# Two PSUM banks for the v projections of a tile, one for the state products of the first pass

## What was changed

The first v pair of a tile still writes to bank 5, the second now writes to bank 6, from where ScalarE copies it. The second pair no longer waits for the copy of the first but for the copy of the previous tile's second pair. The transposes, still in bank 5, wait for the copy of the first pair. Bank 6 was one of the two that the state products of c = 0 alternated between; these now all use bank 7, and product k waits until the update of k - 1 has read the bank, where it waited for that of k - 2. Phase A of both c is touched, the state products of c = 1 are not. A wait for bank 6 ahead of the first head-wise norm is changed to match.

```diff
         def vpair(n):
             wv = pe_w("v", l, c)
+            bank = 5 + n // 2 % 2
             for ni in range(2):
                 for kt in range(8):
-                    mm = pe.i.matmul(PS[5][:, ni * 256:(ni + 1) * 256], hTs(kt, (n + ni) * 128, 128), wv[:, kt, :], start=(kt == 0), stop=(kt == 7))
+                    mm = pe.i.matmul(PS[bank][:, ni * 256:(ni + 1) * 256], hTs(kt, (n + ni) * 128, 128), wv[:, kt, :], start=(kt == 0), stop=(kt == 7))
...
             vpair(tt * 4)
             yield
-            pe.wait_ge(s_qe, l, c, "v", tt * 4 + 1)
+            if j == 0:
+                pe.wait_ge(s_la, l, 3, 2)
+            else:
+                p = before(c, tt, 1)
+                pe.wait_ge(s_qe, l, p[0], "v", p[1] * 4 + 3)
             vpair(tt * 4 + 2)
             yield
             if tt >= 1:
-                pe.wait_ge(s_qe, l, c, "v", tt * 4 + 3)
+                pe.wait_ge(s_qe, l, c, "v", tt * 4 + 1)
                 ktrans(tt - 1)
...
-            s_qe.inc(act.on(a.copy(VT[c][:, tt * 1024 + 512:(tt + 1) * 1024], PS[5][:]), s_qm, l, c, "v", tt * 4 + 3), l, c, "v", tt * 4 + 3)
+            s_qe.inc(act.on(a.copy(VT[c][:, tt * 1024 + 512:(tt + 1) * 1024], PS[6][:]), s_qm, l, c, "v", tt * 4 + 3), l, c, "v", tt * 4 + 3)
...
     def st_bank(c, k):
-        return 6 + k % 2 if c == 0 else 7
+        return 7
 
     def pe_st(l, c, k):
         b = st_bank(c, k)
         if c == 0:
-            if k < 2:
-                pe.wait_ge(s_la, l, 3, 2 + k)
+            if k == 0:
+                pe.wait_ge(s_la, l, 3, 3)
             else:
-                pe.wait_ge(s_sv, l, c, "T", k - 2, 1)
+                pe.wait_ge(s_sv, l, c, "T", k - 1, 1)
...
             if c == 0:
                 if i == 0:
-                    pe.wait_ge(s_sv, l, 0, "T", NT - 1, 1)
+                    pe.wait_ge(s_qe, l, 1, "v", NT - 1)
```

## The program it belongs to

```python
def gla_chunked(q, k, v, g, s0):          # g: log decay, per position and key channel
    ...
    b = jnp.cumsum(g, axis=2)             # within a chunk
    b_last = b[:, :, -1]
    ...
    scores = jnp.einsum('bnihd,bnijhd,bnjhd->bnhij', q, decay, k)
    o_intra = jnp.einsum('bnhij,bnjhe->bnihe', scores, v)
    k_to_end = k * jnp.exp(b_last[:, :, None] - b)
    u_chunk = jnp.einsum('bnjhd,bnjhe->bnhde', k_to_end, v)
    a_chunk = jnp.exp(b_last)

    def step(s, inp):
        a_c, u_c = inp
        return a_c[..., None] * s + u_c, s
    s_final, s_start = lax.scan(step, s0, (a_chunk, u_chunk))
    o_inter = jnp.einsum('bnihd,bnhde->bnihe', q * jnp.exp(b), s_start)
    return (o_intra + o_inter), s_final

# in gla_branch: a forward and a backward direction, summed, then a head-wise RMSNorm
o_f, s_f = gla_chunked(q, k, v, log_decay(0), s0[:, 0])
o_b, s_b = gla_chunked(flip(q), flip(k), flip(v), flip(log_decay(1)), s0[:, 1])
```

## The kernel as it stood

| | us |
|---|---|
| median of 3 runs | 1508.62 (1496.33 to 1576.47) |
| profiled execution | 1491.04, its span 1490.0 |
| PE busy | 1113.6 (75%) |
| DVE busy | 967.7 (65%) |
| ACT busy | 662.2 (44%) |

### Its profile

How to read it: one execution, slowest core, us unless ns; L and a number is a source line. 1 busy time by engine, 2 the same in 40 slices (tenths; PEclk the granted TensorE clock), 3 DMA queues, 4 the chain that set the end, 5 groups by cost and what they waited for, 6 DMA issues and landing times.

```text
span 1490.0 us, 20904 instructions; the slowest of 8 cores (1480.0 to 1490.0 us)
## 1 busy us (share of the span) xinstructions
PE 1113.6 (75%) x7551; PEld 625.7 (42%) x7648; DVE 967.7 (65%) x1421; ACT 662.2 (44%) x1116; POOL 119.9 (8%) x175
## 2 busy tenths in 40 slices
PE   0323899258766768999998589729876688999995
PEld 0113854134433554444443475315443463444442
DVE  5977699955555677887568577966444662235556
ACT  2348653345555652333216565445555652222223
POOL 2800000210000011000000000000000000000000
PEclk9756999569997558999999699959988558999998
DMA  9992738991113000566957638601132100259114
GB/s 166 193 139 87 170 94 133 157 160 26 22 26 51 26 20 3 92 92 134 194 117 159 198 79 131 64 19 48 24 43 43 29 11 9 35 112 212 16 57 170
DMA packets 172180, 132.68 MB, mean 89 GB/s; under 512 B 52720, under 2 KB 145456, under 8 KB 171056
## 3 DMA queue, kind: packets, MB, share of 16 engines
q1 hardware_dynamic: 85520, 90.35, 24.8%
q0 software_dynamic: 86560, 41.00, 22.9%
HBM read 132.76 MB, written 39.55 MB: 116 GB/s over the span
## 4 chain that ended last, share of the span: by engine, by line
PE 52%; DVE 25%; ACT 12%; issue 6%; DMA 3%; SPq 0%; another core or an unknown queue 0%; DVEq 0%; ACTq 0%
PE ps L1787 14%; PE ps L1789 7%; PE ps L1850 6%; PE ps L1392 4%; PE ps L1101 4%; PE ps L1385 3%; DVE T L1191 3%; DVE T L1193 3%; ACT hT L790 2%; PE ps L1332 2%; DMA tb_bt<-stg 2%; PE ps L771 2%; DVE T L1192 1%; DVE E L1222 1%; DVE E L1199 1%
## 5 line engine op out<-in xcount | busy, mean ns | idle before, releaser
L1787 PE MATMUL ps<-hT,wbf 128*128 128x512 bf16 x1001 | 243.1, 383 | 12.7 <-DVE yb L1710 9.6
L1805 ACT ACTIVATE sg<-ps 128x512 f32<-128x512 f32 x128 | 76.4, 597 | 243.6 <-PE ps L1789 236.1
L1787 PEld LDWEIGHTS ps<-hT,wbf 128*128 128x128 bf16 x1024 | 99.4, 99 | 129.4 <-issue 17.0
L1850 PE MATMUL ps<-mg,wbf 128*128 128x512 bf16 x503 | 111.3, 379 | 7.2 <-DVE mg L1822 4.7
L1255 PE MATMUL ps<-hT,wbf 128*128 128x512 bf16 x499 | 111.2, 379 | 0.9 <-issue 0.3
L502 POOL DMA_DIRECT2D wbf<-w_in x42 | 37.1, 883 | 758.1 <-PE ps L1789 319.7
L1817 DVE TENSOR_TENSOR mg<-sg,ps 128x512 bf16<-128x512 f32 x64 | 43.9, 686 | 81.2 <-ACT sg L1805 80.1
L1821 DVE TENSOR_TENSOR tAb<-sg,ps 128x512 f32<-128x512 f32 x64 | 44.0, 687 | 67.8 <-ACT sg L1805 67.2
L1101 PE MATMUL ps<-wbf,hT 128*128 128x256 bf16 x512 | 62.1, 284 | 33.7 <-ACT hT L790 33.7
L1850 PEld LDWEIGHTS ps<-mg,wbf 128*128 128x128 bf16 x512 | 49.8, 98 | 68.0 <-issue 8.6
L1255 PEld LDWEIGHTS ps<-hT,wbf 128*128 128x128 bf16 x512 | 49.2, 98 | 59.9 <-issue 1.6
(11 more groups left out here) (257 smaller groups left out, 2173.1 us busy)
## 6 DMA issues: line engine op xcount, KB each, us to landing
wbf<-w_in POOLq DMA_DIRECT2D x32, 512.0 KB, 8.3
wbf<-w_mod POOLq DMA_DIRECT2D x24, 512.0 KB, 23.5
xt<-x SPq DMA_DIRECT2D x4, 2048.0 KB, 46.2
tb_bt<-stg SPq DMA_DIRECT2D x32, 256.0 KB, 3.8
Bt<-tb_bt SPq DMA_DIRECT2D x8, 1024.0 KB, 8.6
GT<-tb_gt SPq DMA_DIRECT2D x16, 512.0 KB, 5.7
xo<-x SPq DMA_DIRECT2D x4, 2048.0 KB, 24.9
xs_scr<-xo SPq DMA_DIRECT2D x4, 2048.0 KB, 9.2
```

Source lines behind the costliest of these rows:

```text
L1787: pe.i.matmul(b1[:], wm[:, kt, oc2 * 128:(oc2 + 1) * 128], hTs(kt, tt * 512, 512), start=(kt == 0), stop=(kt == 7))
L1805: s_ma.inc(act.i.activation(SG[q % 2][:], PS[(q % 2) * 2][:], AF.Sigmoid), l, part, b, oc2, tt)
L1850: mm = pe.i.matmul(PS[q % 6][:], wv[oc // 2][:, kt, (oc % 2) * 128:(oc % 2 + 1) * 128], mg[:, kt * T + tt * 512: kt * T + (tt + 1) * 512], ...
```

## Forecast, written ahead of the run

The first pass was taken as bound by its tile chain, the second by PE, DVE and ACT stepping together. Minus 4.8 plus 17 gave about plus 12 us; 1518 us was expected, range 1500 to 1534.

## Measured

Run time went up by 1.0%.

The kernel became 1.0% slower: ratio 1.010, 95% interval 1.0078 to 1.0123. Its median is 1510.91 us over 20 runs against 1496.42 us over 20 runs of the kernel before. Ratios and intervals are of the fast executions alone, medians are over all. The three times known ahead of the prediction (median 1508.62) held two of the upper ones of these twenty.

The account below looks back on a forecast made before the run.

Parts of the forecast that it names:

- The direction and the sum: Whole kernel: minus 4.8 us in the first passes plus 17 in the second passes, about plus 12 us, so slower.
- The gain of the first pass: First pass: second v pair starts at once in its own bank, saving about 0.6 us a tile, 8 tiles, minus 4.8 us.
- the second wait: First pass: the 0.88 us wait before the transposes also goes, but what follows them has slack there.
- The q projection behind the wait: Second pass: next logits and q projection move onto the chain behind the fourth product, 2.3 us for each of three transitions.
- The wait of the second product: Second pass: a tile's second product also waits for the first update, eating the saved copy wait, about 0.4 us a tile.
- Stages behind that don't change: Stages behind the two passes of the gated-linear-attention stage's first half: no change in time.
- The way to no loss: Both passes: q projections at full clock and copy waits worth their whole 19.5 us, giving about 1500 us.

## Looking back

### Why the prediction was right, and where its terms were off

The main cause of the result: with one PSUM bank for the state products, the fourth product of a tile waits for the third update of the state, and PE's next logits and q projection wait behind it. In the first transition between tiles, the q projection began at 431.37 us and took 3.59 us at half clock, all of it on the path; before, it ran from 428.90 us while ScalarE and VectorE worked, and ended before the next exponentials did. With that wait put into the kernel before and nothing else, the kernel took 1.0137 times as long (interval 1.0098 to 1.0176), about as much as or more than with the whole change (1.010). With the fourth product moved behind the q projection in the changed kernel, banks and waits kept, the ratio to before was 0.9994 (0.9976 to 1.0012).

Point by point:

- **The direction and the sum.** The forecast was plus 12 us, from minus 4.8 in the first pass and plus 17 in the interleaved pass. On core 4 the stages changed by minus 7.4 and plus 20.8 us, together plus 13.4; the whole kernel by 1.0%, about 15 us. Both terms were sized too small, by 2.6 and 3.8 us, and that the errors nearly cancelled is luck. The 1518 us forecast don't follow from the sum: 1508.62, the median known then, plus 12 is 1520.6, and 1518 would need a start of about 1506. With the 1496.42 us of twenty runs the same sum gives 1508.6, close to the 1510.91 measured.
- **The gain of the first pass: right mechanism, too small.** The second v pair was said to start at once and save 0.6 us a tile of a wait of 0.77. It saved 0.93 us a tile (first logits to fourth transposes 44.77 us before, 41.07 after, four tiles), the whole wait and a little more. Two v banks in the first pass alone made the kernel 0.57% faster (ratio 0.9943, interval 0.9922 to 0.9965). That the second wait, 0.88 us ahead of the transposes, is worth nothing by itself fits: q begins earlier, but the second logits wait 1.01 us for the exponentials.
- **The q projection behind the wait: right mechanism, mis-sized.** It was taken as 2.3 us for each transition between tiles, a middle of 1.4 at full clock and 2.9 at half. From the second v pair to the next k projection, the stretch in which it lies, the first layer's three transitions grew by 3.57, 3.44 and 3.56 us on core 4, and over eight cores and both layers by 3.4 on average (13.5 us against 10.1). The clock was the term to blame: every q projection of these transitions ran at half clock (3.59 us for eight matmuls, 1.90 at full), the first logits took 0.60 in place of about 0.38 us. With matmuls added in the pauses to keep PE busy, the q projections took 1.90 us, the same stretch 11.3 us, and the two interleaved passes together lost 13.4 us less. So the order alone costs 1.2 to 1.3 us a transition, near the 1.4 forecast for full clock; at half clock it was 3.4 and not 2.9.
- **The wait of the second product: right where PE had run at full clock, else nothing.** It was put at 0.4 us a tile. From the k projection to the second v pair it took 5.43 us in the first tile and 5.15 in each of the others after the change: the product now waits for the first update, whatever is saved at the copy. Before, it took 4.75 us where PE ran at full clock, so the loss is 0.7 and 0.4 us there; but in the third tile, with matmuls at half clock, it took 6.33. Over eight cores and both layers the average was 5.18 us before and 5.22 after. The 3.2 us forecast for all eight tiles were in fact about 0.4, and this covered part of what was missing in the term of the q projection, which is luck again.
- **Stages behind that don't change: missed by 2.4 us.** Behind the last interleaved pass every one of the eight cores took longer, 334.6 to 335.4 us against 331.9 to 333.2. The cause stays open.
- **The way to no loss** was said to be a q projection at full clock and all copy waits gained. It did not come about: the copies' waits did vanish everywhere (10.4 and 9.1 us before, none after), but in the interleaved pass they turned into the wait for the first update, and the clock was at half. The kernel with filled pauses, its transitions at full clock, took 1.0018 times as long as before.

Between 427.44 and 430.48 us PE ran nothing, though the next logits and the q projection needed nothing that the product waited for: in the kernel before they ran right behind it, from 427.96 us on. They could not pass the product. The page "TensorE: Matmul & The Clock Gate" of the Trainium skill says in its section "Step-by-step: what each phase is for" that the matmuls "stay in program order", only weight loads being pulled ahead. The trace agrees, by that pause of 3.04 us.

As for the clock, one order of instructions ran with 0.77 granted and 3.59 us per q projection with the pauses empty, and with 0.94 and 1.90 us with them filled. The same page of the Trainium skill says in its section "What's actually happening" that activity releases the throttle, between a half and a full rate. The runs agree.

### What to carry to other kernels

Before a PSUM bank is taken from one user and given to another, look in each engine's order at what stands behind the wait that gets longer: here a product of 0.3 to 0.4 us held back logits and a projection that had been hidden, and each transition became 2.4 to 4.2 us longer. If the bank must be shared, issue independent work ahead of the waiting instruction; that alone took the loss of 1.0% to none. Better still is not to share it where the gain doesn't need it: with the second v bank in the first pass alone, and two banks left to the state products, the kernel was 0.57% faster than before, the best of those measured. And price work on TensorE behind a pause of some 3 us at the clock that the rows behind such pauses show, not at the one of dense stretches.

### What was not expected of the hardware

- Extra matmuls made the changed kernel faster: with 60 more (20 in each of the first three tiles) in each interleaved pass PE was busy 53.80 us in place of 50.16, and the pass took 69.50 us in place of 76.31 (core 4, first layer).
- The state products of 128 columns did not keep the clock up. Between pauses of 3.24 and 3.04 us with one product in between, that product and the one behind ran at half rate (0.43 and 0.42 us in place of 0.30), and the whole q projection behind them too.
- What follows a pause does not always begin at the same clock. Between the passes PE waits 3.14 us before the change and 4.18 after. From the transposes behind that wait to the first k projection it took either about 4.6 us or 5.2 to 5.5, the transposes then wholly at half clock (1.01 us in place of 0.61 for eight); with the shorter pause it was the longer time in 5 of 16 cases (eight cores, two layers), with the longer pause also in 5 of 16. So a difference of 0.8 us between two kernels on one core there says nothing of the change.
